# A hybrid decoder layer: transposing the normalized x by DMA instead of by TensorE

**Trace summary.** One profiled execution on the slowest core, in us unless ns is written; L12 is line 12 of the kernel. 1 busy time (PEld: TensorE's weight loads), 2 busy tenths in 40 slices (PEclk: granted clock), 3 DMA queues, 4 the chain that ended last, 5 costly groups with the idle time before them and its releaser, 6 DMA issues.

```text
span 826.2 us, 13399 instructions; the slowest of 8 cores (823.9 to 826.2 us)
## 1 busy us (share of the span) xinstructions
PE 647.9 (78%) x3882; PEld 318.8 (39%) x3882; DVE 419.6 (51%) x1290; ACT 360.9 (44%) x722; POOL 426.8 (52%) x383
## 2 busy tenths in 40 slices
PE   0158838799887888798869988888878887988873
PEld 0102313444443444344434444444434444444431
DVE  1225505555556555655555556555575555555551
ACT  1201421555554555355555554555535554554431
POOL 2322421555664666466655665466636664665553
PEclk9999778898998999899989999899989998999996
DMA  8999970221221212222221222222202223112101
GB/s 174 185 248 199 195 144 1 77 78 52 77 78 31 84 67 76 77 77 77 77 78 64 90 63 73 70 77 76 71 34 77 77 78 102 35 45 77 52 27 51
DMA packets 24476, 70.05 MB, mean 85 GB/s; under 512 B 2126, under 2 KB 7632, under 8 KB 24404
## 3 DMA queue, kind: packets, MB, share of 16 engines
q1 hardware_dynamic: 15860, 55.55, 19.9%
q0 software_dynamic: 8544, 13.63, 10.9%
HBM read 66.03 MB, written 16.78 MB: 100 GB/s over the span
## 4 chain that ended last, share of the span: by engine, by line
PE 22%; DVE 19%; issue 18%; POOL 15%; DMA 12%; ACT 11%; DVEq 1%; POOLq 1%; ACTq 0%; SPq 0%
PE p L313 13%; DMA stage<-w_ada 9%; ACT onb L508 6%; POOL y L256 4%; POOL xb L277 4%; ACT junk L468 4%; POOL S L282 4%; DVE lnst L609 3%; DVE gnst L609 3%; DMA stage<-w_in 3%; PE pq L395 3%; PE p L356 2%; POOL zr L286 2%; DVE T L573 2%; PE p L308 2%
## 5 line engine op out<-in xcount | busy, mean ns | idle before, releaser
L313 PE MATMUL p<-w_in_sb,hT 128*128 128x512 bf16 x1280 | 316.7, 397 | 6.4 <-ACT vh L517 3.6
L313 PEld LDWEIGHTS p<-w_in_sb,hT 128*128 128x128 bf16 x1280 | 125.4, 101 | 147.6 <-issue 27.9
L313 PE MATMUL pq<-w_in_sb,hT 128*128 128x512 bf16 x512 | 118.5, 385 | 20.3 <-DVE tmpz L621 20.3
L508 ACT ACTIVATE onb<-p,gnb,gnr 128x128 bf16<-128x128 f32 x128 | 48.1, 456 | 172.5 <-DVE gnb L705 172.5
L395 PE MATMUL pq<-w_out_sb,yT 128*128 128x512 bf16 x512 | 117.5, 383 | 3.3 <-DVE stage L744 1.8
L595 DVE TENSOR_SCALAR rtmp<-ssq 128x1 f32<-128x1 f32 x32 | 4.9, 154 | 204.6 <-ACT junk L468 204.6
L247 POOL TENSOR_TENSOR gnr<-gnr,neghalf 128x4 f32<-128x4 f32 x32 | 32.5, 1015 | 101.8 <-DVE gnr L694 101.8
L313 PEld LDWEIGHTS pq<-w_in_sb,hT 128*128 128x128 bf16 x512 | 49.7, 100 | 89.8 <-issue 37.5
L277 POOL TENSOR_TENSOR xb<-xb,tmpz 128x1024 f32<-128x1024 f32 x32 | 75.5, 2360 | 1.7 <-DVE tmpz L621 1.7
L282 POOL TENSOR_TENSOR S<-T,gCt 128x512 f32<-128x512 f32 x30 | 38.0, 1267 | 71.6 <-DVE zra L775 36.2
L621 DVE SCALAR_TENSOR_TENSOR tmpz<-pq,zr,gp 128x1024 f32<-128x1024 f32 x32 | 41.1, 1284 | 65.3 <-POOL zr L286 65.3
(11 more groups left out here) (117 smaller groups left out, 999.0 us busy)
## 6 DMA issues: line engine op xcount, KB each, us to landing
xf<-x SPq DMA_DIRECT2D x32, 512.0 KB, 4.6
xb<-x SPq DMA_DIRECT2D x32, 512.0 KB, 5.5
out<-xb SPq DMA_DIRECT2D x32, 512.0 KB, 2.6
w_in_sb<-w_in POOLq DMA_DIRECT2D x10, 512.0 KB, 32.3
stage<-w_ada POOLq DMA_DIRECT2D x8, 512.0 KB, 15.2
stage<-w_in SPq DMA_DIRECT2D x8, 512.0 KB, 9.7
w_out_sb<-w_out POOLq DMA_DIRECT2D x2, 1024.0 KB, 55.2
stage<-w_ada POOLq DMA_DIRECT2D x2, 1024.0 KB, 41.5
```

The source lines that it names most:

```text
L313: ins = e.matmul(ps, lhsT=hT[c % 2][:, k, :], rhs=w_in[:, k, col0:col0 + 512], start=(k == 0), stop=(k == 7))
L508: ins = e.activation(out=onb[g % 2][:, hs], in_=p7[:, hs], func=AF.Identity, scale=gnr[g % 2][:, h:h + 1], bias=gnb[g % 2][:, h:h + 1])
```

**Timings so far.**

- median of 3 runs: 827.76 us (827.67 to 828.98)
- profiled execution: 827.71 us, span of its slowest core 826.2 us
- spans of the 8 cores: 823.9 to 826.2 us
- busy share of TensorE (PE) / its weight loads: 78% / 39%
- busy share of VectorE (DVE) / ScalarE (ACT) / GpSimd (POOL): 51% / 44% / 52%
- mean granted TensorE clock, slowest core: 0.939 of full speed
- 400 to 426 us: one round of the loop, of about 20.9 us, and the beginning of the next

**Reference program.**

```python
mod = silu(c) @ w_ada + b_ada
shift, scale, gate = split(mod, 3)
h = rmsnorm(x, g_pre) * (1 + scale) + shift
gu, gv, gg, rq, rk, rv, rg = split(h @ w_in)          # 7 x 512 columns
y_gmlp = gu * (tril(w_s) @ layernorm(gv) + b_s) * silu(gg)   # in chunks of 128 positions
y_ret = groupnorm(retention(rotary(rq), rotary(rk), rv)) * silu(rg)
y = rmsnorm(concat(y_gmlp, y_ret) @ w_out, g_post)
out = x + gate * y
```

**Patch.** SyncE issues one transposing DMA per chunk from `xsb` to `hT`, as soon as `xsb` is written and the last projection that reads that buffer of `hT` is over. TensorE's transposes of x and ScalarE's half of `hT` are gone. VectorE applies scale and shift to all eight pieces, in place in `hT`, where it handled four pieces out of PSUM. The tile `p4` is left with the gate rows.

```diff
--- before.py
+++ after.py
@@ -25,8 +25,8 @@
 
 
 SEMS = (
-    "pe_ada pe_s0 pe_q0 pe_xT pe_gv pe_k pe_v pe_yT pe_rg pe_gg pe_qkT pe_z pe_sc pe_mix pe_kv pe_u pe_o pe_gate pe_gb "
-    "act_c act_trig0 act_sin act_cos act_sq act_xs act_hT act_on act_vh act_yT act_rg act_gg act_qkT act_z act_sb "
+    "pe_ada pe_s0 pe_q0 pe_gv pe_k pe_v pe_yT pe_rg pe_gg pe_qkT pe_z pe_sc pe_mix pe_kv pe_u pe_o pe_gate pe_gb "
+    "act_c act_trig0 act_sin act_cos act_sq act_xs act_on act_vh act_yT act_rg act_gg act_qkT act_z act_sb "
     "dve_ones dve_id dve_pos dve_tb dve_tsin dve_tcos dve_ws dve_sq0 dve_s0 dve_r0 dve_lq dve_shgs dve_cast dve_q0 dve_f0 dve_f1 dve_f2 "
     "dve_ab0 dve_s4 dve_ms dve_gr0 dve_row dve_gp dve_rt dve_hT dve_gst dve_gmv dve_gr dve_gb dve_lst dve_lmv dve_lr dve_lb "
     "dve_ug dve_yg dve_rot dve_vp dve_msk dve_T dve_zr dve_zt "
@@ -34,7 +34,7 @@
 ).split()
 DMA_SEMS = (
     "c0 c1 c2 wa0 wa1 wa2 wa3 wq0 wq1 wq2 wq3 w_gv w_rv w_rg w_gg w_gu w_o gate s4 "
-    "x0 x1 x2 xb0 xb1 xb2 o0 o1 o2"
+    "xT0 xT1 x0 x1 x2 xb0 xb1 xb2 o0 o1 o2"
 ).split()
 
 
@@ -160,6 +160,13 @@
                     e.wait_ge(s_["act_xs"], c - 2)
                 load(xf[c % 3][:], x_d[c * 128:(c + 1) * 128, :], f"x{c % 3}")
 
+            def x_transpose(c):
+                e.wait_ge(s_["act_xs"], c + 1)
+                if c >= 2:
+
+                    e.wait_ge(s_["pe_u"], c - 1)
+                e.dma_start_transpose(out=hT[c % 2][:], in_=xsb[c % 2][:]).then_inc(d_[f"xT{c % 2}"], 16)
+
             load(cpk[:], cpk_d[:, :], "c0")
             load(identf[:], ident_d[:, :], "c0")
             load(sel[:], sel_d[:, :], "c0")
@@ -171,6 +178,7 @@
             load(gngB[:], gng_d[:, :], "c2")
             load(gbias, rows_d[:, 0:D], "c2")
             load(gpost, rows_d[:, D:2 * D], "c2")
+            x_transpose(0)
             e.wait_ge(s_["pe_ada"], 8)
             for k in range(8):
                 if k >= 4:
@@ -182,6 +190,8 @@
             load(s4b[:], s4[1:2, :], "s4")
             front(4)
             for s in range(G + 3):
+                if s + 1 < G:
+                    x_transpose(s + 1)
                 if s + 5 < G:
                     front(s + 5)
                 if s < G:
@@ -298,22 +308,11 @@
             e.wait_ge(s_["dve_ones"], 1)
             e.matmul(p5[:, 0:NB], lhsT=ones_f[:], rhs=sqs[:], start=True, stop=True).then_inc(s_["pe_s0"], 1)
 
-            def x_transpose(c):
-                e.wait_ge(s_["act_xs"], c + 1)
-                if c > 0:
-                    e.wait_ge(s_["dve_hT"], c)
-                else:
-                    e.wait_ge(s_["dve_id"], 1)
-                for k in range(8):
-                    ins = e.transpose(p4b[:, k * 128:(k + 1) * 128], xsb[c % 2][:, k * 128:(k + 1) * 128], identb[:])
-                ins.then_inc(s_["pe_xT"], 1)
-
             def project(ps, c, col0):
                 for k in range(8):
                     ins = e.matmul(ps, lhsT=hT[c % 2][:, k, :], rhs=w_in[:, k, col0:col0 + 512], start=(k == 0), stop=(k == 7))
                 return ins
 
-            x_transpose(0)
             e.wait_ge(s_["dve_lq"], 2)
             for k in range(8):
                 e.wait_ge(d_[f"wq{k % 4}"], 16 * (k // 4 + 1))
@@ -355,8 +354,6 @@
                     for k in range(8):
                         ins = e.transpose(p6b[:, k * 128:(k + 1) * 128], y[c % 2][:, k * 128:(k + 1) * 128], identb[:])
                     ins.then_inc(s_["pe_yT"], 1)
-                if s + 1 < G:
-                    x_transpose(s + 1)
                 if s < G:
                     if s == 0:
                         e.wait_ge(d_["w_rg"], 32)
@@ -398,7 +395,7 @@
                 if s in (1, 3):
                     b = s // 2
                     e.wait_ge(s_["dve_row"], 1)
-                    e.wait_ge(s_["dve_hT"], s + 2)
+                    e.wait_ge(s_["dve_id"], 1)
                     e.wait_ge(s_["dve_ug"], s)
                     e.matmul(p4[:], lhsT=sel[0:2, b * 128:(b + 1) * 128], rhs=grow[:, 0:512], start=True, stop=True)
                     e.matmul(p5[:], lhsT=sel[0:2, b * 128:(b + 1) * 128], rhs=grow[:, 512:1024], start=True, stop=True).then_inc(s_["pe_gb"], 1)
@@ -470,20 +467,8 @@
             def xs(c):
                 e.wait_ge(s_["pool_rs"], c + 1)
                 if c >= 2:
-                    e.wait_ge(s_["pe_xT"], c - 1)
+                    e.wait_ge(d_[f"xT{c % 2}"], 16 * (c // 2))
                 e.activation(out=xsb[c % 2][:], in_=xf[c % 3][:], func=AF.Copy, scale=rstd[:, c % NX:c % NX + 1]).then_inc(s_["act_xs"], 1)
-
-            def hT_half(c):
-                b = c // NCH
-                e.wait_ge(s_["pe_xT"], c + 1)
-                if c == 0:
-                    e.wait_ge(s_["dve_shgs"], 3)
-                if c >= 2:
-                    e.wait_ge(s_["pe_u"], c - 1)
-                for k in range(4):
-                    ins = e.activation(out=hT[c % 2][:, k, :], in_=p4b[:, k * 128:(k + 1) * 128], func=AF.Identity,
-                                       scale=gsT[:, k, b:b + 1], bias=shT[:, k, b:b + 1])
-                ins.then_inc(s_["act_hT"], 1)
 
             sq(0)
             sq(1)
@@ -495,7 +480,6 @@
             e.activation(out=sin0[:], in_=f0[:], func=AF.Sin, scale=TWO_PI_SAFE).then_inc(s_["act_trig0"], 1)
             e.wait_ge(s_["dve_f2"], 1)
             e.activation(out=cos0[:], in_=f0b[:], func=AF.Sin, scale=TWO_PI_SAFE).then_inc(s_["act_trig0"], 1)
-            hT_half(0)
             for s in range(G + 2):
                 c = s - 1
                 if 0 <= c < G:
@@ -523,8 +507,6 @@
                     if c >= 2:
                         e.wait_ge(s_["pe_z"], c - 1)
                     e.activation(out=yT[c % 2][:], in_=p6b[:, :], func=AF.Copy).then_inc(s_["act_yT"], 1)
-                if s + 1 < G:
-                    hT_half(s + 1)
                 if s < G:
                     e.wait_ge(s_["pe_rg"], s + 1)
                     if s > 0:
@@ -595,12 +577,11 @@
                 e.tensor_scalar(out=rtmp[:, c % NX:c % NX + 1], in0=ssq[:, c % NX:c % NX + 1], scalar1=1.0 / D, scalar2=EPS,
                                 op0=ALU.mult, op1=ALU.add).then_inc(s_["dve_rt"], 1)
 
-            def hT_half(c):
+            def modulate(c):
                 b = c // NCH
-
-                e.wait_ge(s_["act_hT"], c + 1)
-                for k in range(4, 8):
-                    ins = e.tensor_scalar(out=hT[c % 2][:, k, :], in0=p4b[:, k * 128:(k + 1) * 128], scalar1=gsT[:, k, b:b + 1],
+                e.wait_ge(d_[f"xT{c % 2}"], 16 * (c // 2 + 1))
+                for k in range(8):
+                    ins = e.tensor_scalar(out=hT[c % 2][:, k, :], in0=hT[c % 2][:, k, :], scalar1=gsT[:, k, b:b + 1],
                                           scalar2=shT[:, k, b:b + 1], op0=ALU.mult, op1=ALU.add)
                 ins.then_inc(s_["dve_hT"], 1)
 
@@ -659,7 +640,8 @@
                                    op0=ALU.add, op1=ALU.mult).then_inc(s_["dve_shgs"], 1)
             e.wait_ge(s_["pe_s0"], 1)
             e.tensor_scalar(out=r0t[:], in0=p5[:, 0:NB], scalar1=1.0 / D, scalar2=EPS, op0=ALU.mult, op1=ALU.add).then_inc(s_["dve_r0"], 1)
-            hT_half(0)
+            e.wait_ge(s_["dve_shgs"], 3)
+            modulate(0)
             e.wait_ge(s_["dve_shgs"], 3)
             e.tensor_tensor(out=sqt[:], in0=x0T, in1=gsT[:], op=ALU.mult).then_inc(s_["dve_sq0"], 1)
             e.wait_ge(s_["dve_sq0"], 2)
@@ -735,7 +717,7 @@
                 if s + 3 < G:
                     rt(s + 3)
                 if s + 1 < G:
-                    hT_half(s + 1)
+                    modulate(s + 1)
                 if s % 4 == 2 and s // 4 + 1 < G // 4:
                     table(s // 4 + 1)
                 if s == 1:
```

**Estimate beforehand.** The prediction took a chain passing from engine to engine once a chunk, about 20.9 us, as the bound, with no engine full. 827.8 us less 14 (31 chunks times 0.45 us), added work hidden, gave 814 us, range 806 to 836.

**Outcome.** Change in run time: +5.2%.

The changed kernel takes 870.75 us (870.38 to 873.24) against 828.12 us for the kernel before, in runs side by side: a ratio of 1.052, 95% interval 1.0498 to 1.0542. It is 42.6 us slower, and outside the predicted range.

A forecast was written before the change was run, and what follows sets the result against it.

The forecast's parts named there:

- The step that failed: VectorE's scale and shift: eight pieces take about 1.2 us and end near where msT's wait ends anyway.
- the bounds of 1.2 and 2.2 us: VectorE's eight pieces: 2.2 us at the pace of four from PSUM, 1.2 us at the smallest instruction's 0.15 us.
- The gain: TensorE's eight transposes of x leave the chain: 0.45 us a chunk, times 31 chunks, is 14 us.
- the transfers stay hidden: Transfer to hT: can start at 405.9 us, wanted about 423.7; twice the bytes land in 5.5 us.
- The strongest rival: VectorE's SBUF pieces hold GpSimd's rstd and residual 1.2 us, net 0.75 us a chunk; chance of slower by over 0.2%: 0.23.

**Why the prediction was wrong.**

The main cause: VectorE's scale and shift, now wholly in SBUF, are held for 2.20 us a round by GpSimd's addition of the residual, which runs at that time. The eight pieces take 4.07 us instead of 1.87 and keep VectorE from the decay mask's product (msT), the state's sum (T) and with them GpSimd's state product (S), all on the chain that sets the round. With the residual moved ahead of rstd on GpSimd, out of the pieces' way, the pieces took 1.87 us and the kernel 812.97 us; with the pieces moved ahead of the wait for the sum of squares on VectorE it took 811.73 us; with the pieces in SBUF where the change has them, but x still transposed by TensorE and no transposing transfer, they took 4.06 us and the kernel 885.99 us.

- The forecast was 814 us, 14 us faster; measured were 870.75 against 828.12 us. The step that failed is the sentence that eight pieces take about 1.2 us and end near where the wait for msT ends anyway. It left out that VectorE could be held at that place. Unhindered they take 1.87 us, within the bounds of 1.2 and 2.2 us that the rows gave, and even so msT starts 0.47 us later behind the rms step than before the change (1.90 us with the residual moved, against 1.43), more than the change saves; in their place they take 4.07. Against the 1.10 us of the four pieces before, VectorE's part grew by 2.97 us: 0.77 of it work, 2.20 stall. Of that, 0.32 us came back since the rms step started so much earlier in the round, and some 0.6 us went into waits that stood there before (0.22 us of VectorE for msT, the rest of the state's product on GpSimd, which came behind the residual). What is left is the 2.05 us a round.
- The gain was put at 0.45 us a round, TensorE's transposes of x in the chain. The whole of it reaches the Silu of the second gate, which starts 4.21 us after the transposing of y instead of 4.66. Of it 0.32 us is left at the rms step, and 0.31 to 0.32 us is what the round gains where the stall is kept out of the comparison (22.94 against 23.26 us with the pieces in SBUF and x transposed by TensorE; 20.58 with the pieces moved, against 20.89 before). The loss lies at qk's transposes, whose weights now stand behind 0.47 us of idle time: TensorE arrives sooner, and GpSimd's rotary additions have only just ended (415.57 us, by 414.31 plus 1.26). That the kernel with the pieces moved, at 811.73 us, comes near the forecast of 814 does not bear out its sum: of the 13.2 us that it gains on the kernel before between the fourth and the 29th transposing of y, 7.7 come from the six rounds with a sine table, of which the forecast says nothing.
- That the transfers stay hidden was right for the loop: 3.7 us from issue to landing, with some 16 us to spare. At the start, while the weights are loaded, the longest took 25.1 us, and VectorE waited 18.0 us for two of them; at the fourth transposing of y the kernel was only 0.9 us behind, while TensorE in the kernel before waited 13.1 us for weights in its first round.
- The strongest rival, at about 851 us, named the right pair of engines at the right place, and turned it round: GpSimd was to be held by VectorE for 1.2 us. GpSimd's residual takes 2.36 us before the change and 2.35 after it (means); VectorE is the one that waits, and for nearly the whole of the other's operation.

The trace of before had the stall already. In six of the seven rounds with a sine table, VectorE's first table operation (L573), with both inputs in SBUF, ran beside the residual and took 2.33 to 2.39 us. One of them:

```profile
423.70 1.10 DVE L603 TENSOR_SCALAR hT<-p,gsT,shT 128x128 bf16<-128x128 bf16 x4
...
424.47 2.35 POOL L277 TENSOR_TENSOR xb<-xb,tmpz 128x1024 f32<-128x1024 f32 x1
424.71 2.39 DVE L573 TENSOR_TENSOR T<-posf,cpk_sb 128x256 f32<-128x256 f32 x1
...
428.35 0.42 DVE L580 TENSOR_TENSOR T<-T 128x256 f32<-128x256 f32 x1
```

An operation of the same size takes 0.42 us when GpSimd is still. In the one round that is left the table's first operation ran ahead, and the next one, a cast with a single SBUF input (L576, 0.29 us elsewhere), was held:

```profile
336.11 0.42 DVE L573 TENSOR_TENSOR T<-posf,cpk_sb 128x256 f32<-128x256 f32 x1
336.15 2.57 POOL L277 TENSOR_TENSOR xb<-xb,tmpz 128x1024 f32<-128x1024 f32 x1
336.63 2.25 DVE L576 CAST T<-T 128x256 int32<-128x256 f32 x1
```

Operations that read PSUM were not held. The pieces of x from PSUM reach 0.33 us into the residual, and none of the 128 takes over 0.35 us. The decay mask's product and the state's sum, each with one input in PSUM and one in SBUF, lie wholly within the residual in the round before the change (403.34 to 405.70 us) and take 0.69 and 0.68 us, as long as behind it after the change (0.68 and 0.67). So the residual did not slow VectorE as such. After the change the pieces meet the residual first, and the table runs behind it unhindered; so a round with a table loses 0.67 us only (26.38 less 25.71), and one without loses 2.05.

The Trainium skill, "SBUF — State Buffer", section "Who interferes with whom", says that VectorE and GpSimd share a pair of SBUF ports, which VectorE needs in its two-port modes and, to read, with two SBUF inputs, and that the later of the two is blocked for the other's whole instruction. The traces agree in what they show: pieces from SBUF held for 2.20 us, pieces from PSUM not. Who asked first can't be read from the records: a held piece's begins 0.09 us before the residual's (396.66 and 396.75 us), while the table operation that begins 0.04 us before it (336.11 and 336.15 us) is not held, and the residual takes 2.57 us instead of 2.35. That the ports are the reason and nothing else between the two engines was not isolated by a run.

**What to carry to other kernels.**

Before an operation of VectorE is moved from PSUM to SBUF, look in the timeline at what GpSimd runs at that moment, and count the whole of its operation as a possible wait. The trace of before told it here: an operation whose duration differs nearly sixfold between two places (2.38 and 0.42 us) has met something there. And before a change that loses is dropped, try another place for it: here an exchange of two calls turned 5% slower into 2% faster. But weigh it against what reordering gives the old kernel, which with the residual ahead of rstd took 809.08 us and stayed ahead. Not run were the earlier place for the old kernel's own pieces, and both moves together in the changed one.

**What was not expected of the hardware.**

- A transposing transfer of 128 x 1024 two-byte elements from SBUF to SBUF lands in 3.7 us (median). The plain loads of x beside it, of twice the bytes, land in 3.7 us (for the normalization) and 4.5 us (for the residual).
- Two-byte data in SBUF made a small piece hardly cheaper: one takes 0.307 us (median) against 0.336 from PSUM, and in a sequence they follow each other every 0.22 us (eight in 1.87 us) against 0.25 (four in 1.10 us).
- GpSimd's rstd, one element per partition, does not hold VectorE: with the residual moved ahead of it, it takes its 0.56 us in the midst of the pieces, and the eight still take 1.87 us.
